# A hybrid decoder block on eight cores: the static instruction order is built by an event-driven rehearsal, and the first MLP tile is spread over three attention tiles

### What does this kernel compute?

```python
def block(x):                                  # x: (8, 8192, 1024) float32
    h = rms_norm(x, g1)
    cols = h @ w_in                            # 1024 -> 4864 columns, cut up below
    A = hgrn2(q, f, i, g)                      # gated linear recurrence, 4 heads of 128
    B = swa(q, k, v)                           # window 128, 8 heads, 2 kv heads, sinks
    mixed = sigmoid(gate_a) * (A @ w_branch_a) + sigmoid(gate_b) * (B @ w_branch_b)
    x = x + mixed @ w_out
    h2 = rms_norm(x, g2)
    gate, val = split(h2 @ w_up)               # 1024 -> 2 * 2816
    conv = conv_b + sum(conv_w[tap] * shift(gate, tap) for tap in range(3))
    return x + (gelu(conv) * val) @ w_down     # 2816 -> 1024
```

### What was edited?

- `Plan` runs an event-driven rehearsal. Each unit's follow-up work is a generator that asks for an engine, a buffer slot or a finished item in turn; an engine takes the longest-waiting request when it comes free, with small biases by kind. The order of every engine is the order in which the rehearsal started things. ScalarE prefers work of its loaded table, by a penalty (`HOLD`) instead of fixed windows.
- TensorE takes from two streams. First attention tile 0 and tile 1, tile 1 behind by 14 us of work. Then all attention tiles 2 to 15, and beside them all MLP tiles, by `DUE`: the first MLP tile is due between 0.25 and 3.2 attention tiles, later ones at one per tile; what is left runs alone.
- One ring of 9 weight slots replaces rings of 4 and 5. `fetch` asks for weights in order of use, with caps per kind. `DN_FROM` 34 leaves no down weight to be cast in both MLP tiles 0 and 1 (there are 34 MLP pieces).
- For attention tile 1, the eight pairs `ga`, `gb` stand ahead of its blocks. In the first stage the MLP's buffers `ef` serve as six more float32 scratch slots.

```diff
-PERIOD = 14.0
-N_XT, N_WA, N_WF, N_XS, N_FA, N_BA, N_EF = 8, 4, 5, 4, 8, 16, 3
-DN_FROM = 22
+LEAD, SLACK, X1_FROM, XR_AT = 14.0, 10.0, 17, 3
+DUE = ((0.0, 0.0), (0.25, 0.0), (2.6, 0.667), (3.2, 1.0))
+HOLD, PATIENCE = 5.0, 0.8
+NORM_AT, MLP_AT, F_AFTER = (3, 4, 5, 6), (16, 18, 20, 21), ("wb", 0, 0)
+N_XT, N_W, N_XS, N_FA, N_BA, N_EF = 8, 9, 4, 8, 16, 3
+CAP_A, CAP_F, CAP_FIRST = 5, 4, 8
+DN_FROM = 34
...
+    def choose(self):
+        one, two = self.streams[0]
+        if not one and not two:
+            self.streams.pop(0)
+            self.spent = [0.0, 0.0]
+            if not self.streams:
+                return None
+            one, two = self.streams[0]
+        if len(self.streams) == 2:
+            late = self.spent[0] - LEAD - self.spent[1]
+        else:
+            late = self.due(self.spent[0] / self.full[0]) * self.full[1] - self.spent[1]
+        rank = []
+        for i, s in enumerate((one, two)):
+            if s and self.ready(s[0]):
+                ahead = late if i == 0 else -late
+                if ahead < SLACK or not (two if i == 0 else one):
+                    rank.append((ahead, i))
+        if not rank:
+            return None
+        i = min(rank)[1]
+        u = (one, two)[i].pop(0)
+        self.spent[i] += self.cost(u)
+        return u
...
     def a_units(self, t):
...
+        if t == 1:
+            u += fill
+            fill = []
         for b in range(NB):
             u += self.block(t, b, fill[3 * b:3 * b + 3])
...
     def run(self):
+        self.streams = [[self.a_units(0), self.a_units(1) if n > 1 else []],
+                        [[u for t in range(2, n) for u in self.a_units(t)], [u for t in range(n) for u in self.f_units(t)]]]
...
-        rows = [[self.first_units()]] + [[self.a_units(t + 2) if t + 2 < n else [], self.f_units(t)] for t in range(n)]
...
+    def fetch(self, kind):
+        if kind == "F":
+            yield "done", F_AFTER
+        for key in self.first[kind]:
+            while self.held[kind] >= (CAP_F if kind == "F" else CAP_FIRST if key[1] < 2 else CAP_A):
+                yield "room", kind
+            self.held[kind] += 1
+            yield "slots", self.w, key
+            self.go(self.bring(*key))
+            if key[1] <= self.keep(key[0]):
+                yield "done", ("issued",) + key
```

More of the change, by code:

```diff
@@ L126, in __init__, with take, give @@
     def __init__(self, n):
-        self.free = [(-1e9, i, None) for i in range(n)]
+        self.free = [(i, None) for i in range(n)]
         self.slot = {}
         self.before = {}
[L131 to L136, removed]
+        self.asking = []
+    def take(self, key):
+        i, held = self.free.pop(0)
         self.slot[key] = i
         self.before[key] = held
[L139 to L144, removed]
+    def give(self, key):
+        self.free.append((self.slot[key], key))
 class Plan:
@@ L178, in __init__ @@
         self.count()
[L181 to L232, removed]
-        else:
[L234 to L237, removed]
+    def later(self, when, what, *args):
+        self.events.append((when, self.tick, what, args))
+        self.tick += 1
+        i = len(self.events) - 1
+        while i and self.events[(i - 1) // 2] > self.events[i]:
+            j = (i - 1) // 2
+            self.events[i], self.events[j] = self.events[j], self.events[i]
+            i = j
@@ new lines, in pop @@
+    def pop(self):
+        top, last = self.events[0], self.events.pop()
+        if self.events:
+            self.events[0] = last
+            i, n = 0, len(self.events)
+            while True:
+                j = 2 * i + 1
+                if j + 1 < n and self.events[j + 1] < self.events[j]:
+                    j += 1
+                if j >= n or self.events[i] <= self.events[j]:
+                    break
+                self.events[i], self.events[j] = self.events[j], self.events[i]
+                i = j
+        return top
@@ new lines, in go @@
+    def go(self, chain):
+        for ask in chain:
+            kind = ask[0]
+            if kind == "done":
+                if ask[1] in self.fin:
+                    continue
+                self.await_.setdefault(ask[1], []).append(chain)
+            elif kind == "slots":
+                ring, keys = ask[1], ask[2:]
+                if not ring.asking and len(ring.free) >= len(keys):
+                    for k in keys:
+                        ring.take(k)
+                    continue
+                ring.asking.append((keys, chain))
+            elif kind == "room":
+                self.queueing[ask[1]] = chain
+            elif kind == "at":
+                self.later(max(self.now, ask[1]), "go", chain)
+            else:
+                eng, key = ask
+                self.queue[eng].append((self.now + (BIAS_FIRST if key[0] == "xn" and key[1] < 2 else BIAS.get(key[0], 0.0)), self.tick, key, chain, self.now))
+                self.tick += 1
+                self.idle.add(eng)
+            return
@@ new lines, in give @@
+    def give(self, ring, key):
+        if ring is self.fa and ring.slot[key] >= N_FA and ("g", 1, 0) in self.end:
+            return
+        ring.give(key)
+        if ring is self.fa and ("g", 1, 0) in self.end:
+            ring.free = [f for f in ring.free if f[0] < N_FA]
+        while ring.asking and len(ring.free) >= len(ring.asking[0][0]):
+            keys, chain = ring.asking.pop(0)
+            for k in keys:
+                ring.take(k)
+            self.later(self.now, "go", chain)
@@ new lines, in finish, with pick, rank @@
+    def finish(self, key, chain):
+        self.fin[key] = self.now
+        for c in self.await_.pop(key, ()):
+            self.go(c)
+        if chain is not None:
+            self.go(chain)
+    def pick(self, eng):
+        if self.free[eng] > self.now + 1e-9 or not self.queue[eng]:
+            return
+        q = self.queue[eng]
+        load = 0.0
+        if eng == "act":
+            def rank(e):
+                t = self.TABLES.get(e[2][0])
+                return e[0] + (0.0 if t is None or self.table in t else HOLD), e[1]
+            e = min(q, key=rank)
+            t = self.TABLES.get(e[2][0])
+            if t is not None and self.table not in t:
+                if self.now - e[4] < PATIENCE - 1e-6:
+                    if self.woken != e[4]:
+                        self.woken = e[4]
+                        self.later(e[4] + PATIENCE, "poke", eng)
+                    return
+                self.table = (2 if self.end and ("G", 0, 0) in self.end else 0) if 2 in t else 1
+                load = 1.3
+        else:
+            e = min(q, key=lambda e: e[:2])
+        q.remove(e)
+        key, chain = e[2], e[3]
+        long = load + (self.MOVE if eng == "dma" else self.LONG)[key[0]]
+        self.free[eng] = self.now + long
+        self.at[key] = self.now + load
+        if eng == "dma":
+            if key[0] != "wc":
+                self.order["sp"].append(key)
+            self.later(self.now + long + 2.2, "finish", key, chain)
+        else:
+            self.order[eng].append(key)
+            if key[0] == "wc":
+                self.later(self.now + long, "go", chain)
+            else:
+                self.later(self.now + long + 0.16, "finish", key, chain)
+        self.later(self.now + long, "poke", eng)
@@ L371, in ready @@
     def ready(self, u):
[L373 to L382, removed]
@@ new lines, in run_pe @@
+    def run_pe(self):
+        while self.free["pe"] <= self.now + 1e-9 and self.streams:
+            u = self.choose()
+            if u is None:
+                return
+            if self.now > self.free["pe"] + 0.05:
+                self.lost.append((round(self.free["pe"], 2), round(self.now - self.free["pe"], 2), u))
+            if self.fills(u):
+                for bk in self.banks_of(u):
+                    self.bank.take(bk)
+            self.order["pe"].append(u)
+            self.start[u] = self.now
+            self.free["pe"] = self.end[u] = self.now + self.cost(u)
+            self.later(self.end[u] + 0.17, "unit", u)
+            self.later(self.end[u], "poke", "pe")
@@ L387, in run @@
+        self.spent = [0.0, 0.0]
+        self.full = [sum(self.cost(u) for u in self.a_units(2)), sum(self.cost(u) for u in self.f_units(0))]
         if n > 1:
             for i in range(4):
-                self.xt.take(("own", i), -50.0)
-        now = 6.0
-        rows = [[self.first_units()]] + [[self.a_units(t + 2) if t + 2 < n else [], self.f_units(t)] for t in range(n)]
[L392 to L414, removed]
-                self.start[u], self.end[u] = at, now
-                self.eng["pe"].append((at, len(self.eng["pe"]), u))
-                pos[i] += 1
-                done[i] += self.cost(u)
-                self.after(u, now + 0.2)
-                for key in self.load_of.get(u, ()):
-                    self.uses[key] -= 1
-                    if self.uses[key] == 0:
-                        self.last_use[key] = u
```

(303 more changed lines are left out.)

382 lines of the change are left out of this document (90 added, 292 removed).

### What did one profiled run look like?

The page is one execution under the profiler, slowest core; times in us unless marked ns, Lnnn a source line. Parts: engine busy times, 40 slices in busy tenths (PEclk is TensorE's granted clock), DMA queues, the critical chain, the costliest instruction groups (busy, mean ns, idle before and its releaser), DMA issues.

```text
span 3921.7 us, 66200 instructions; the slowest of 8 cores (3899.0 to 3921.7 us)
## 1 busy us (share of the span) xinstructions
PE 3598.9 (92%) x19951; PEld 1914.3 (49%) x20326; DVE 2187.4 (56%) x3403; ACT 1984.3 (51%) x2946; POOL 476.3 (12%) x1157
## 2 busy tenths in 40 slices
PE   5876978969999999999999999999999999999999
PEld 2332444444554645545454554545445464544565
DVE  4454554635656566555556655565555646555544
ACT  5652643615636265563636646364563626556222
POOL 1021120110110101001010100101011010100100
PEclk8987989989999999999999999999999999999999
DMA  6548977586584856748476573846648485664774
GB/s 148 120 111 228 240 175 219 155 226 215 158 254 147 241 190 182 233 159 260 156 205 229 169 252 134 261 170 200 235 148 258 147 241 190 182 232 159 233 216 156
DMA packets 363480, 768.16 MB, mean 196 GB/s; under 512 B 183936, under 2 KB 184320, under 8 KB 363136
## 3 DMA queue, kind: packets, MB, share of 16 engines
q1 hardware_dynamic: 352192, 725.79, 58.2%
q0 software_dynamic: 10512, 37.23, 6.1%
q10 hardware_dynamic: 432, 0.88, 0.1%
HBM read 662.60 MB, written 98.57 MB: 194 GB/s over the span
## 4 chain that ended last, share of the span: by engine, by line
PE 69%; DMA 9%; issue 7%; DVE 6%; ACT 5%; SPq 2%; POOL 1%; DVEq 0%; ACTq 0%; POOLq 0%; another core or an unknown queue 0%
PE psum L1489 47%; PE psum L1619 8%; PE psum L1606 5%; DMA xt<-x 4%; DMA xt<-x1scr 3%; PE psum L1536 3%; PE psum L1599 2%; DVE xs L1239 1%; SPq L1038 1%; POOL nst L1427 1%; PE psum L1530 1%; PE psum L1558 1%; PE psum L1547 1%; DVE fa L1265 1%; POOL mixT L1455 0%
## 5 line engine op out<-in xcount | busy, mean ns | idle before, releaser
L1489 PE MATMUL psum<-h2T,wF 128*128 128x512 bf16 x5515 | 1310.5, 381 | 56.5 <-DMA h2T<-xs 24.4
L1489 PE MATMUL psum<-hT,wA 128*128 128x512 bf16 x3861 | 931.1, 382 | 44.1 <-DVE ef L1374 16.1
L1489 PEld LDWEIGHTS psum<-h2T,wF 128*128 128x128 bf16 x5632 | 544.6, 98 | 709.2 <-issue 85.6
L1619 PE MATMUL psum<-wF,act 128*128 128x256 bf16 x5632 | 688.4, 275 | 37.3 <-DVE gbuf L1357 16.4
L1619 PEld LDWEIGHTS psum<-wF,act 128*128 128x128 bf16 x5632 | 555.5, 99 | 194.5 <-issue 46.9
L1489 PEld LDWEIGHTS psum<-hT,wA 128*128 128x128 bf16 x3960 | 382.1, 98 | 490.0 <-issue 68.9
L1193 ACT ACTIVATE ef<-psum,cft 128x512 f32<-128x512 f32 x352 | 272.6, 775 | 666.6 <-PE psum L1489 666.1
L1369 DVE SCALAR_TENSOR_TENSOR ef<-psum,cft,ef 128x512 f32<-128x512 f32 x352 | 263.7, 749 | 402.5 <-ACT ef L1193 400.4
L1082 ACT ACTIVATE xs<-xt 128x1024 bf16<-128x1024 f32 x128 | 135.0, 1055 | 657.9 <-DMA xt<-x 426.3
L1383 DVE TENSOR_TENSOR act<-ef,psum 128x512 bf16<-128x512 f32 x352 | 239.3, 682 | 133.3 <-PE psum L1489 108.1
L1197 ACT ACTIVATE ef<-ef 128x512 f32<-128x512 f32 x352 | 218.7, 628 | 177.4 <-DVE ef L1374 176.1
(11 more groups left out here) (150 smaller groups left out, 3685.2 us busy)
## 6 DMA issues: line engine op xcount, KB each, us to landing
wF<-wscr SPq DMA_DIRECT2D x442, 512.0 KB, 4.7
wA<-wscr SPq DMA_DIRECT2D x378, 512.0 KB, 5.2
xt<-x SPq DMA_DIRECT2D x128, 512.0 KB, 6.4
xt<-x1scr SPq DMA_DIRECT2D x128, 512.0 KB, 5.9
x1scr<-xt SPq DMA_DIRECT2D x64, 512.0 KB, 8.9
y<-xt SPq DMA_DIRECT2D x64, 512.0 KB, 12.3
wF<-wscr SPq DMA_DIRECT2D x56, 384.0 KB, 5.0
wF<-wall POOLq DMA_DIRECT2D x38, 512.0 KB, 9.4
```

The source lines that it names most:

```text
L1489: inst = h.matmul(bank(*u)[:], lhsT=w[:, kc * stride + c0:kc * stride + c0 + 128], rhs=src[:, kc, :], start=kc == 0, stop=kc == 7)
L1619: inst = h.matmul(ps, lhsT=act[:, c, cut(b)], rhs=w[:, (c % 8) * 256:(c % 8 + 1) * 256], start=c == 0 and b % 2 == 0, stop=c == NFC - 1 an ...
```

### What were the times without the change?

| what | value |
|---|---|
| median of 3 executions | 3919.47 us (3916.76 to 4339.48) |
| the profiled execution's own time | 3923.26 us |
| its span, slowest core (6) | 3921.7 us; the cores lie from 3899.0 to 3921.7 |
| mean granted TensorE clock, core 6 | 0.969 |
| TensorE matmul busy | 3598.9 us, 92% |
| VectorE, ScalarE, GpSimd busy | 56%, 51%, 12% |
| HBM read, written | 662.60 MB, 98.57 MB |

### What was predicted before the run?

TensorE was taken to bound the kernel: 3709 us at the middle's pace, about 213 us lost in the 3921.7 us span, 75 of them kept, so 138 us gained and 3780 us predicted, range 3700 to 3870.

### What happened to the run time?

The kernel now needs 6.9% less time.

The changed kernel is faster: ratio 0.9315 to the kernel before, 95% interval 0.9288 to 0.9342. The profiled execution took 3649.85 us, against 3923.26; 273 us less, about twice what was forecast. (The plain medians, 3789.74 and 3918.11 us, hold executions in which one die ran at a lowered clock; ratios leave them out, and where the profiled execution was such a one, its lines are from the other die.)

What follows compares the result with a forecast made beforehand.

Steps and rivals of the forecast that it cites:

- The middle has little to give, its idle time is unrecorded matmuls: TensorE in the long middle: its 4.5% idle is largely missing records, so the middle changes by less than 20 us.
- At the middle's pace the whole takes 3709 us: Whole kernel: all 20326 weight loads at the middle's 5.48 per us take 3709 us, about 213 us below the profiled span.
- 138 us in the first 1500 us: Early losses: of 213 us lost, nearly all early, about 40 us of start and 35 us of the rest stay; 138 gained.
- Long single waits early go: TensorE's early waits (22.7 us on h2T, 12.3 on a weight tile, 16.4 and 13.0 on mixing) are losses the change acts on.
- Attention with little MLP beside it starves: Strongest counter-case: attention beside a quarter of MLP work loses 100 us more over some 450 us, start gains 60; about 3960 us.

### Why the direction was right and the size wrong

The forecast said faster, 3780 us, by 138 us gained in the first 1500 us and less than 20 in the middle. The kernel gained 273 us in its profiled execution. The main cause of the measured outcome is the new order in which ScalarE, VectorE, GpSimd and the queues take their work: with TensorE kept on its old sequence from tile 2 on and all else new, the kernel took 3716 to 3723 us, some 200 us less than the kernel before; with TensorE's new sequence and all else old, it was 0.6% slower, by its slowest core. "All else" includes the new first stage, to which some 35 of the 200 us may belong (1216 loads for 1072 in the first 300 us, an estimate at that stretch's pace), and the one ring of weights, which no run had by itself.

**"The middle has little to give, its idle time is unrecorded matmuls": this step failed.** Between 1500 and 3000 us the kernel before showed 67.7 us of TensorE idle and 155 matmuls fewer than weight loads, and the forecast took one for the other. Missing records do look like idle time, but they were the smaller part: a core of the same execution whose trace lacks none was idle for 56.8 us. In the changed kernel the two cores show 16.3 and 7.6 us. So nearly 50 us of idle time went in that stretch alone, and 8610 loads were done in it for 8221. The idle time was waiting, and the list of waits had named it: 58.8 us in all, the largest item 24.5 us for GpSimd's mixing. In the one chain that was followed, a late row load stopped ScalarE at a square, then VectorE and GpSimd at the small steps behind it, with the mixing queued behind those. Issuing the row loads earlier in the old kernel made the waits for mixing go, but other waits took part of their place: on core 0 idle time in the stretch fell from 66.9 to 56.9 us, and loads rose by 109 of the 397 that the whole change gains there. What held back the rest was not taken apart.

**"At the middle's pace the whole takes 3709 us": a floor that was none.** It follows from the step before. The pace became 8610 / 1500 = 5.74 loads per us, which gives 20326 / 5.74 = 3541 us.

**"138 us in the first 1500 us": too small as well.** By 1500 us the changed kernel stood 566 + 395 = 961 loads ahead on core 6 (566 of them in the first 800 us), 175 us at the old pace of 5.48. Loads are a rough measure, since a load for a down product has half as much matmul behind it as most others. Weighted by the busy time of each kind of matmul, on core 4, the lead is an estimated 130 us at 800 us, 200 at 1500 and 280 at 3000, of 284 us in the end. By that estimate some 60 us of the gain above forecast fell before 1500 us, and about as much in the middle.

**"Long single waits early go": right.** None of the waits of 22.7, 16.4 or 13.0 us is left, and 300 to 400 us runs at a granted clock of 1.00 instead of 0.81. But what was named as their remedy was mostly not it. Spreading the first MLP tile is worth about 25 us: with it alone undone the ratio is 0.938 instead of 0.932. Casting the down weights once gains nothing on the slowest core by itself in the old kernel (ratio 0.9992, interval 0.9953 to 1.0031), and some 20 us on the median core; its waits moved to other units.

**"Attention with little MLP beside it starves": it did not**, in the changed kernel: 300 to 800 us ran at 95% busy and clock 0.98. It comes near to it with the 7 us windows of ScalarE put back: there TensorE was busy 89% of that stretch at 0.95, and the kernel lost 3.1 points. Without the stretch the same windows cost 1.0 point, 38 us. The stretch pays because the windows went: with the windows in place it makes the kernel slower (0.963 with it, 0.948 without), and without them faster.

**How the gain divides.** In ratios to the kernel before, each taken on one chip: all of the change but the stretch and the removal of windows gives 0.948; the windows' removal, with the preference for the loaded table in their place, takes it to 0.938; the stretch to 0.932. Of the first and largest part, issuing the row loads up to 20 us earlier gives 1.6 points (64 us) when done alone in the old kernel. The rest, over 3 points, was not taken apart. Some 40 us of it may lie in the first 300 us, where the two first attention tiles got another order and more scratch slots: 1256 loads for 1090 on core 0 with the stretch undone, at 1256 / 300 = 4.2 per us; this is an estimate from the traces, and no run had that stage alone.

### What carries over to other kernels?

Before calling idle time an artefact of the record, add up the waits that the trace names in that stretch, or look for a core whose trace is complete; here both left more than 55 of 67.7 us as real. In a program of fixed orders, an operation that waits for a load holds up all that is queued behind it, on its engine and on the next ones: issue such a load well earlier (20 us here, for 1.6 points). Parts of such a change interact: a cost measured beside one neighbour (3.1 points) may be a third of that beside another (1.0).

### What did the runs show of the hardware?

Missing matmul records do leave holes in the busy time, if small ones: at 8221 and 8222 loads in the same 1500 us, the core with 155 records missing shows 67.7 us of idle time and the core with none 56.8 us; in the changed kernel, with 162 missing and none, 16.3 and 7.6 us. In every trace here they are cores 0 and 6 that lack records.

ScalarE's table loads, 1283 ns each, number 340 in the changed kernel and 323 with the windows put back alone: the windows did save loads, 17 or some 22 us of ScalarE, and the kernel was 3.1 points slower with them, so what they cost is not table loads; that it is delay was argued and not measured.

And one program ran unlike on the cores of one chip: with TensorE's old order and all else new, core 0 took 3679.0 us at clock 0.991 and core 6 3721.6 us at 0.985. Most of the difference lies between 300 and 800 us, where TensorE waited 17.5 us for float32 weight tiles on core 0 and 50.3 us on core 6; why these tiles land later there the traces do not say.
